# Merge stage: one 512-column operand for both halves of an activation chunk, GpSimd merging

## The diff under test

The high and low halves of an activation chunk lie side by side (`X_pair`, `Y_pair`), so that one product reads both as 512 columns. In the merge stage a `w_hi` tile meets both halves in one product of 512 columns into a whole PSUM bank, and the `w_lo` tile meets the high half in one of 256 columns that is added to the bank's first half. The two halves of each bank are then added by a VectorE reduction into SBUF, from where ScalarE takes the sigmoids. The attention side uses the four banks of `S`, the pool side the four of `G`. The last sum of a turn and its split into `M_hi` and `M_lo` are done by GpSimd. The last projection takes its four column blocks in the banks of `S` and `G`, each pair once.

```diff
+O_BANK = [2, 3, 0, 1]
 IN2_TURNED = [2, 4, 4, 4, 4, 4, 4, 4, 4]
 
...
     fifth = []
     for n in range(4):
-        fifth += block("w_out_2", n * NW, NW, ALL, "M", n % 2)
+        fifth += block("w_out_2", n * NW, NW, ALL, "M", O_BANK[n])
     return {"P1": first, "P3": third, "P5": fifth}
 
 
@@ -279,10 +280,10 @@
 stage("P3", 65, "yp0", A=1, D=2)
 stage("P3", 71, "inb8", A=1)
 stage("P3", 71, "yp1", A=1, D=2)
-stage("P4", 7, "gate_a", A=1)
-stage("P4", 15, "gate_p", A=1)
-stage("P4", 19, "br_a", D=1)
-stage("P4", 23, "br_p", A=1, D=3)
+stage("P4", 7, "gate_a", A=1, D=1)
+stage("P4", 15, "gate_p", A=1, D=1)
+stage("P4", 19, "br_a", D=2)
+stage("P4", 23, "br_p", D=2, G=3)
 for _n in range(4):
     stage("P5", 8 * _n + 7, f"o{_n}", A=2, D=1 if _n < 3 else 3)
 stage("P5", 31, "fin", D=8, G=1)
@@ -348,8 +349,8 @@
         w_lo, at = put("w_lo", at, [P, SPLIT, SUB, NW], f32r)
         x, at = put("x_res", at, [P, NT, D_MODEL])
         X_AT = at
-        x_hi, at = put("X_hi", at, [P, KC, TOK], f32r)
-        x_lo, at = put("X_lo", at, [P, KC, TOK], f32r)
+        x_pair, at = put("X_pair", at, [P, KC, 2, TOK], f32r)
+        x_hi, x_lo = x_pair[:, :, 0, :], x_pair[:, :, 1, :]
         mats, at = put("mats", at, [P, 8, P])
         vecs, at = put("vecs_sb", at, [P, V_COLS])
         stat, at = put("stat", at, [P, 96])
...
         Y_AT = (room - 64 - 32 * KB) // 32 * 32
-        y_hi, _ = put("Y_hi", Y_AT, [P, KC, TOK], f32r)
-        y_lo, _ = put("Y_lo", Y_AT + 16 * KB, [P, KC, TOK], f32r)
+        y_pair, _ = put("Y_pair", Y_AT, [P, KC, 2, TOK], f32r)
+        y_hi, y_lo = y_pair[:, :, 0, :], y_pair[:, :, 1, :]
...
         pool_edge, _ = put("pool_edge", AR + 10 * KB, [P, 4, 2, PAD])
 
-        sig, _ = put("sig", AR, [P, 2, 4, TOK])
+        sig, at = put("sig", AR, [P, 2, 4, TOK])
+        br, _ = put("br", at, [P, 4, TOK])
         m_hi, at = put("M_hi", AR + 16 * KB, [P, KC, TOK], f32r)
         m_lo, at = put("M_lo", at, [P, KC, TOK], f32r)
...
         OPER = {"X": (x_hi, x_lo), "Y": (y_hi, y_lo), "M": (m_hi, m_lo)}
+        PAIR = {"X": x_pair, "Y": y_pair}
+
+
+        def token_bank(bank, tt):
+
+            return G[:, bank, tt, :] if bank < 2 else S[:, 2 * (bank - 2) + tt, :]
+
+        S_BANKS = [S[:, k, :] for k in range(4)]
+        G_BANKS = [G[:, k // 2, k % 2, :] for k in range(4)]
 
 
         raw_in = [sem(f"raw_in{k}") for k in range(RAW)]
@@ -614,9 +625,23 @@
                     for tt in range(NT):
                         tok = slice(P * tt, P * (tt + 1))
                         for k, (a, w) in enumerate(((hi, w_hi), (hi, w_lo), (lo, w_hi))):
-                            ins = nc.tensor.matmul(G[:, bank, tt, 0:n], a[:, c0 + c, tok], w[:, s % SPLIT, c, 0:n],
+                            ins = nc.tensor.matmul(token_bank(bank, tt)[:, 0:n], a[:, c0 + c, tok], w[:, s % SPLIT, c, 0:n],
                                                    start=first and c == 0 and k == 0,
                                                    stop=last and c == SUB - 1 and k == 2)
+                ins.then_inc(used, 1)
+
+            def gemm_pair(s, loop, slot, lhs, c0, banks, first, last):
+
+                pe.wait_ge(lo_ready, count(s, loop, 1))
+                both = PAIR[lhs]
+                for c in range(SUB):
+                    for j, bank in enumerate(banks):
+                        cut = slice(P * j, P * (j + 1))
+                        nc.tensor.matmul(bank, w_hi[:, s % SPLIT, c, cut],
+                                         both[:, c0 + c, :, :].rearrange("p a q -> p (a q)"),
+                                         start=first and c == 0, stop=False, skip_group_check=True)
+                        ins = nc.tensor.matmul(bank[:, 0:TOK], w_lo[:, s % SPLIT, c, cut], both[:, c0 + c, 0, :],
+                                               start=False, stop=last and c == SUB - 1, skip_group_check=True)
                 ins.then_inc(used, 1)
 
             def warm_up(n):
@@ -647,12 +672,9 @@
                     need("P3", 8 * b, "A", done("A", f"inb{b - 2}"))
             for k in range(8):
                 need("P3", k, "D", step("D", "h2_T0", 4 + 2 * k + 2) if k < 4 else done("D", f"h2_T{k - 3}"))
-            need("P5", 0, "D", done("D", "br_a", QUARTERS - 1))
-            need("P5", 6, "D", done("D", "br_p", QUARTERS - 1))
-            need("P5", 16, "A", done("A", "o0"))
-            need("P5", 16, "D", done("D", "o0"))
-            need("P5", 24, "A", done("A", "o1"))
-            need("P5", 24, "D", done("D", "o1"))
+            need("P5", 0, "G", done("G", "br_p", QUARTERS - 2))
+            need("P5", 0, "D", step("D", "br_a", 1, QUARTERS - 1))
+            need("P5", 6, "G", done("G", "br_p", QUARTERS - 1))
 
             def loop_waits(phase, s, i):
...
@@ -671,18 +693,15 @@
                     if b in (6, 7) and s % 8 == 0:
                         pe.wait_ge(dve_side, step("D", f"down{b - 6}", 2, i))
                 else:
-                    after7, after8 = (done("A", "yp1") - done("A", n) for n in ("inb7", "inb8"))
                     if s == 0:
-                        pe.wait_ge(dve_side, i * TURN["P4"]["D"] + step("D", "gate_a", 0) - 3)
-                        pe.wait_ge(act_side, i * TURN["P4"]["A"] + step("A", "gate_a", 0) - after7)
+                        pe.wait_ge(dve_side, i * TURN["P4"]["D"] + step("D", "br_a", 1) - TURN["P4"]["D"])
                     if s == 8:
-                        pe.wait_ge(dve_side, i * TURN["P4"]["D"] + step("D", "gate_a", 0) - 2)
-                        pe.wait_ge(act_side, i * TURN["P4"]["A"] + step("A", "gate_a", 0) - after8)
+                        pe.wait_ge(dve_side, i * TURN["P4"]["D"] + step("D", "br_p", 1) - TURN["P4"]["D"])
+                        pe.wait_ge(act_side, i * TURN["P4"]["A"] + step("A", "gate_a", 0) - (done("A", "yp1") - done("A", "inb8")))
                     if s == 16:
-                        pe.wait_ge(act_side, done("A", "gate_a", i))
-                        pe.wait_ge(dve_side, step("D", "br_a", 0, i))
+                        pe.wait_ge(dve_side, done("D", "gate_a", i))
                     if s == 20:
-                        pe.wait_ge(act_side, done("A", "gate_p", i))
+                        pe.wait_ge(dve_side, done("D", "gate_p", i))
 
             def main(s, loop, slot, phase=None, i=None, local=None):
                 if loop is None:
@@ -703,7 +722,7 @@
                     else:
                         b, p, last, lhs = (local - 16) // 4, local % 4, 3, "X"
                         c0 = 8 * b
-                    gemm(s, loop, slot, (lhs, c0 + SUB * p, b, NW, p == 0, p == last), 4)
+                    gemm_pair(s, loop, slot, lhs, c0 + SUB * p, (S_BANKS, G_BANKS)[b], p == 0, p == last)
 
             def turn_chunks(name, src, chunks, i=None, gain=None):
 
...
                                          ACT.Copy).then_inc(act_side, 1)
                 elif name in ("gate_a", "gate_p"):
                     k = 0 if name == "gate_a" else 1
-                    act.wait_ge(used, count(PHASE["P4"][0], (i, MERGE_SUBS), 8 * (k + 1)))
+                    act.wait_ge(dve_side, done("D", name, i))
                     for c in range(4):
-                        ins = nc.scalar.activation(sig[:, k, c, :], G[:, k, c // 2, TOK * (c % 2):TOK * (c % 2 + 1)], ACT.Sigmoid,
+                        ins = nc.scalar.activation(sig[:, k, c, :], sig[:, k, c, :], ACT.Sigmoid,
                                                    bias=vecs[:, bass.ds(i * 4 + V_MER + KC * k + c, 1)])
                     ins.then_inc(act_side, 1)
-                elif name == "br_p":
-                    act.wait_ge(dve_side, step("D", name, 2, i))
-                    nc.scalar.activation(m_hi[:, bass.ds(i * 4, 4), :], sig[:, 0, :, :], ACT.Copy).then_inc(act_side, 1)
                 elif name[0] == "o":
                     n = int(name[1:])
                     act.wait_ge(used, PHASE["P5"][0] + 8 * (n + 1))
                     for tt in range(NT):
-                        nc.scalar.activation(sq[:, tt, :], G[:, n % 2, tt, :], ACT.Square, scale=D_MODEL ** -0.5,
+                        nc.scalar.activation(sq[:, tt, :], token_bank(O_BANK[n], tt), ACT.Square, scale=D_MODEL ** -0.5,
                                              accum_out=stat[:, 48 + 4 * tt + n:49 + 4 * tt + n]).then_inc(act_side, 1)
                 else:
...
+
+            def add_halves(dst, four):
+
+                banks = four[:, :, :].rearrange("p b (h q) -> p b q h", h=2) if four is S else \
+                    four[:, :, :, :].rearrange("p a b (h q) -> p (a b) q h", h=2)
+                return nc.vector.tensor_reduce(dst, banks, axis=AX.X, op=ALU.add)
...
                     dve.wait_ge(act_side, done("A", name))
                     nc.vector.tensor_tensor(x_lo[:, c + n:c + n + 4, :], y[:, n:n + 4, :], x_hi[:, c + n:c + n + 4, :],
                                             ALU.subtract).then_inc(dve_side, 1)
-                elif name == "br_a":
```

(31 more changed lines are left out.)

## The computation

```python
g = jax.nn.sigmoid(h @ w_merge + b_merge)          # h: 256 x 2048, w_merge: 2048 x 4096
g_a, g_p = jnp.split(g, N_BRANCHES, axis=-1)
merged = g_a * (y_a @ w_br_attn) + g_p * (y_p @ w_br_pool)   # y_a, y_p: 256 x 1024 each
o = merged @ w_out
return x + gate[:, None] * rmsnorm_2(o, post_g)
```

## The kernel as it stood

| | before |
|---|---|
| time, median of 3 runs | 1746.46 us |
| time of the profiled execution | 1746.34 us |
| its span in the trace | 1744.5 us |
| mean granted clock of TensorE | 0.995 of full speed |
| TensorE matmul busy | 1714.7 us, 98% of the span |
| VectorE busy | 1050.4 us, 60% |
| ScalarE busy | 833.7 us, 48% |
| GpSimd busy | 25.3 us, 1% |
| HBM traffic over the span | 206 GB/s |

### Profiler output for the unedited kernel

One profiled execution on the slowest core, in us unless ns is written; L12 is line 12 of the kernel. 1 busy time (PEld: TensorE's weight loads), 2 busy tenths in 40 slices (PEclk: granted clock), 3 DMA queues, 4 the chain that ended last, 5 costly groups with the idle time before them and its releaser, 6 DMA issues. The chain is left out here.

```text
span 1744.5 us, 29334 instructions
## 1 busy us (share of the span) xinstructions
PE 1714.7 (98%) x11197; PEld 1550.1 (89%) x11197; DVE 1050.4 (60%) x1096; ACT 833.7 (48%) x1079; POOL 25.3 (1%) x41
## 2 busy tenths in 40 slices
PE   9999999999999999999999999999999999999997
PEld 6888888789988899889987998799989999999985
DVE  4544536456667667766776667775565545545554
ACT  6446564454444444444454444554434444444442
POOL 1000000010000000000000000000000000000000
PEclk9999999999999999999999999999999999999998
DMA  8542544466777677767777677765445555555562
GB/s 306 182 145 79 180 149 152 157 212 236 263 256 265 215 263 265 262 237 251 253 261 264 237 253 264 260 199 178 157 158 178 186 189 184 182 187 184 172 205 70
DMA packets 170552, 361.73 MB, mean 207 GB/s; under 512 B 10891, under 2 KB 15307, under 8 KB 170192
## 3 DMA queue, kind: packets, MB, share of 16 engines
q1 hardware_dynamic: 168416, 352.63, 60.4%
q0 software_dynamic: 2032, 7.58, 1.3%
HBM read 358.01 MB, written 2.15 MB: 206 GB/s over the span
## 5 line engine op out<-in xcount | busy, mean ns | idle before, releaser
L1192 DVE TENSOR_TENSOR w_lo<-raw,w_hi 128x1024 fp32r<-128x1024 f32 (+2 forms) x576 | 690.5, 1209 | 533.4 <-ACT w_hi L950 530.8
L950 ACT ACTIVATE w_hi<-raw 128x1024 fp32r<-128x1024 f32 (+2 forms) x576 | 596.2, 1046 | 605.5 <-PE G L600 344.8
L600 PE MATMUL G<-Y_hi,w_hi 128*128 128x256 f32 x2080 | 586.2, 282 | 7.2 <-issue 6.2
L600 PE MATMUL G<-Y_hi,w_lo 128*128 128x256 f32 x2080 | 583.4, 280 | 0.0
L600 PE MATMUL G<-Y_lo,w_hi 128*128 128x256 f32 x2080 | 581.9, 280 | 0.0
L600 PEld LDWEIGHTS G<-Y_hi,w_hi 128*128 128x128 f32 x2080 | 392.5, 189 | 10.9 <-issue 9.6
L600 PEld LDWEIGHTS G<-Y_lo,w_hi 128*128 128x128 f32 x2080 | 392.4, 189 | 1.1 <-issue 1.0
L600 PEld LDWEIGHTS G<-Y_hi,w_lo 128*128 128x128 f32 x2080 | 392.3, 189 | 0.0
L617 PE MATMUL G<-w_hi,X_hi 128*128 128x512 f32 (+2 forms) x992 | 384.2, 387 | 1.5 <-DVE w_lo L1192 1.0
L617 PE MATMUL G<-w_hi,X_lo 128*128 128x512 f32 (+2 forms) x992 | 379.7, 383 | 0.0
L617 PE MATMUL G<-w_lo,X_hi 128*128 128x512 f32 (+2 forms) x992 | 379.6, 383 | 0.0
(11 more groups left out here) (264 smaller groups left out, 1018.3 us busy)
## 6 DMA issues: line engine op xcount, KB each, us to landing
raw<-in_w_in SPq DMA_DIRECT2D x144, 512.0 KB, 4.4
raw<-in_w_mlp_in SPq DMA_DIRECT2D x128, 512.0 KB, 6.1
raw<-in_w_mlp_out SPq DMA_DIRECT2D x128, 512.0 KB, 6.7
ada_w<-in_w_ada SPq DMA_DIRECT2D x64, 768.0 KB, 4.3
raw<-in_w_out SPq DMA_DIRECT2D x64, 512.0 KB, 4.6
raw<-in_w_merge SPq DMA_DIRECT2D x64, 512.0 KB, 4.5
raw<-in_w_branch_attn SPq DMA_DIRECT2D x16, 512.0 KB, 4.6
raw<-in_w_branch_pool SPq DMA_DIRECT2D x16, 512.0 KB, 5.5
```

The costliest lines, as they stand in the source:

```text
L600: ins = nc.tensor.matmul(G[:, bank, j // 2, TOK * (j % 2):TOK * (j % 2 + 1)], w[:, s % SPLIT, c, cut], a[:, c0 + c, :], start=first and c ...
L950: nc.scalar.activation(w_hi[:, s % SPLIT, :, 0:n], raw[:, k, :, 0:n], ACT.Copy).then_inc(hi_ready, 1)
L1192: nc.vector.tensor_tensor(w_lo[:, s % SPLIT, :, 0:n], raw[:, k, :, 0:n], w_hi[:, s % SPLIT, :, 0:n], ALU.subtract).then_inc(lo_ready, 1)
```

## On the chip

The edit hardly moved the run time (-0.46%).

The kernel takes 1737.75 us after the change, median of 5 runs (1736.15 to 1739.01), and 1746.46 us before, median of the 5 runs beside them; the ratio is 0.9954, 95% interval 0.9942 to 0.9965, which is 6 to 10 us less. The profiled execution took 1737.71 us, with a span of 1735.9 us against 1744.5.

What follows compares the result with a forecast made beforehand. The prediction took TensorE to bound the merge stage; cheaper pairs would save 8.0 to 10.2 us, taken as 8.5 off 1746.5 us, with the added work off the path: 1738.0 us, range 1733.5 to 1744.5.

Steps and rivals of the forecast that it cites:

- this mechanism: Merge stage, bound by TensorE: the same columns streamed in 16 products a chunk, eight of 512 and eight of 256.
- The price of a pair: Merge stage: 226.7 + 118.5 = 345.2 ns against 355.5, or 346.7 against 360; 8.5 us less taken over 768 pairs.
- The mean of a later turn (118.5 ns): Merge stage before the change: 2.844 us a chunk, 118.5 ns for each of its 24 products.
- The stated span of 8.0 to 10.2 us for this term: Merge stage: time saved over 8 x 96 = 768 pairs, all on the path that sets the end.
- The slack at the gates: Gate hand-over: reduction, four sigmoids, copy and subtraction take 6.6 us against three prepared chunks' 8.3 us; slack 1.6 us.
- the way to a slower kernel that rested on 4.9 us for it: Gate reduction at half rate, GpSimd holding VectorE up: eight hand-overs starve TensorE 2 us each, 1754 us; slower 0.09.
- some 12 us for GpSimd's last merge: Before the last projection's seventh chunk: about 16 us after the branch products, some 12 left after VectorE's 3.7; operations unpriced.
- The danger that it named, GpSimd holding VectorE up: Gate hand-overs: with the reduction at 4.9 us, this would starve TensorE by 2 us at each of eight.
- GpSimd's work off the path: Merge stage: added work is off the path that sets the end if it fits.

## Afterwards

### Why the prediction was right in its total, and where its terms were off

**The main cause.** TensorE bounds the merge stage and each of its products costs more than its columns: with X as the operand one of 256 columns took 120 ns, one of 512 in the last projection 226.7, so 256 columns more cost 106.7 ns and about 13 ns stand beside them. The change streams the same columns in 16 products and weight loads a chunk in place of 24. The prediction named this mechanism, and it held. The stage took 272.35 us before and 266.0 us after, and with the three products put back alone the kernel went from 1737.75 to 1744.24 us and a turn from 66.57 to 68.27 us. 68.27 us is the later turns' length before the change, too. In the ratio to the kernel before that is 0.9954 against 0.9992, five sixths of the gain; it could be had only because GpSimd took the merge, as told below. Which share the products have in it and which the weight loads, whose number falls with theirs, no run parts.

**The price of a pair.** The prediction took the long product at 226.7 ns and the short one at 118.5 to 120 ns, from rows at which each stood among its like, and expected 8.5 us. This is the term that was mis-sized. A pair takes 346.7 ns everywhere (the long product 228.5 to 230 ns), the upper end, while three short products took 350 ns in the gates of the first turn, 353.4 in those of the later ones and 360 in the branches. So the saving is 3.3, 6.8 and 13.3 ns a pair. The gates give 3.0 us in 64 chunks and the branches 3.4 us in 32; the stage gives 6.35 us. With the pair kept in the branches alone a turn took 67.43 us, which splits the 1.70 us in two nearly equal halves. The mean of a later turn (118.5 ns) was right; the pair's second price was the one to take with it: 768 x (355.5 - 346.7) ns = 6.8 us, less 0.4 us as the first turn was that much shorter than the others before the change. The stated span of 8.0 to 10.2 us for this term thus missed the measured 6.35 us: its lower end is 7.9 by its own figures, and its upper end held for the branches alone.

**The place of X.** In the kernel before, with the branch products reading Y in place of X, a turn took 67.20 us. The pair's 66.57 is 0.63 us less than that; the other 1.07 of the 1.70 us, more than half of the gain, are what three short products lose around X in its place and the pair does not. The prediction's single mean could not show this.

**Why the total still came out at 1738.** The predicted 1738.0 us and the measured 1737.75 us agree more closely than the terms. Of the 8.6 us between the two profiled spans, 1.7 us are one stretch of 3.4 us at 1.2 GHz, in the layer before, that the run before had and the run after had not. Five runs of the kernel before had a median of 1746.46 us, 21 later ones 1745.26. The interval of the ratio, 6 to 10 us, just holds 6.35 as it holds 8.7. So the closeness of the total is luck; the direction and the cause are not.

**The slack at the gates.** The prediction gave the chain of reduction, sigmoids, copy and subtraction 6.6 us of 8.3, 1.6 us of slack. The reduction was sized well, 2.29 us for an estimated 2.45, so the way to a slower kernel that rested on 4.9 us for it did not come up. But a chain on ScalarE from the changed kernel shows what the sum left out:

```profile
1395.23 1.28 ACT L1184 ACT_TABLE_LOAD   x1 [4.20 <-DVE sig L1253]
1396.52 1.71 ACT L1184 ACTIVATE sig<-sig,vecs_sb 128x256 f32<-128x256 f32 x4
1398.14 1.04 ACT L969 ACTIVATE w_hi<-raw 128x1024 fp32r<-128x1024 f32 x1
```

The table load for the sigmoid, 1.28 us, stands in the chain. It stood there before the change as well, between the last gate product and the sigmoids:

```profile
1394.77 1.28 ACT L1165 ACT_TABLE_LOAD   x1 [1.82 <-PE G L600]
```

Now it comes behind the reduction. VectorE starts the low half at 1399.22 and is done by 1400.45; TensorE's first product with it starts here:

```profile
1400.86 0.39 PE L640 MATMUL G<-Y_pair,w_hi 128*128 128x512 f32 x1
```

So 0.4 us were left, not 1.6. The Trainium skill, "ScalarE: Activation LUTs", section "What ACT_TABLE_LOAD costs", gives about 1283 ns for the load, and the trace agrees with its 1.28 us. The forecast that no wait would come of it held by a quarter of the margin it claimed.

**GpSimd.** The prediction left some 12 us for GpSimd's last merge and had no price. It took 8.6 us from 1640.57 to the end of `M_lo` at 1649.2, about 3.7 us ahead of the seventh chunk of the last projection. The danger that it named, GpSimd holding VectorE up, is real: three splits a turn took 3.43, 2.05 and 3.43 us for 1.23, and each ended 1.08 us after the GpSimd instruction beside it, as if it did its work only then. They ran in a stretch in which VectorE had only splits to do, and TensorE waited for none. The Trainium skill, "SBUF — State Buffer", section "Who interferes with whom", says that a VectorE instruction with two SBUF inputs contends with a GpSimd one that reads SBUF; this trace agrees.

**What it didn't see: GpSimd's part is needed.** The prediction put GpSimd's work off the path and asked only if it was done in time; it didn't ask what VectorE and ScalarE would do with it. With the adding and splitting put back on them and the pair kept, the kernel took 1744.03 us: the next low half came 9.6 us after the reduction began, where three chunks last 8.3, and TensorE waited 1.5 us a turn. With both undone it took 1750.76 us, slower than before the change: a later turn took 69.87 us for 68.27, with a wait of 1.3 us for the low half that stands behind the reduction. So the three parts are worth, in ratios to the kernel before and to about 0.001 each: the pair -0.0037, GpSimd's merge -0.0035, and what the pair requires, the reductions above all with the layout and the banks, +0.0026.

### What to carry to other kernels

Where TensorE is bound by a row of short products with a weight load for each, merging two that share a weight tile saves time though the columns are the same, here 3.3, 6.8 or 13.3 ns by the pace of the short products; so price the merged form by a row in which it stands as it will stand, and both forms at every place of their operands. Then follow the chain from the last product to the next prepared weight tile, with table loads and the copies that wait behind it in the same queue: three chunks of 2.8 us were 8.3 us of time, of which 0.4 us were left at one spot and -1.3 us would have been at another. A slow engine with nothing to do can take work worth 8.6 us of its time a turn to save the kernel 1.8 us (a turn of 66.57 us for 68.33), and even slow one of them without harm, if that falls in idle time.

### What the runs showed of the hardware

- A product of 256 columns costs 116.7, 117.8 or 120.0 ns, start to start, with a weight load for each; one of 512 costs 226.7 ns among its like and 228.5 to 230 ns between short ones. Between 120.0 and 226.7 ns lie 106.7, which is 256 columns at one a cycle of 2.4 GHz; by that the columns alone are 106.7 and 213.3 ns. In the pair the two products cost 26.7 ns beside their columns, 13.3 ns each on average, whichever place they read.
- With the same content, an operand in one place of SBUF took 120 ns and in another 116.7 ns a product. Letting the branch chunks read the faster place took 1.07 us off a turn. The pair costs 346.7 ns with either operand.
- GpSimd took 3.3 us for an addition and 3.2 us for a subtraction of 128 x 1024 elements in float32 with VectorE active beside it, and 1.8 us for a copy with rounding; VectorE takes 1.23 us for the first two. Where a VectorE split ran as such an addition or subtraction began, GpSimd's ended 2.26 to 2.27 us after the end of that split (1444.16 against 1441.90), and the next split ended 1.08 us after GpSimd's; so the two seem to take turns. No run had GpSimd alone.
- Stretches of 3.4 us at half clock came once or twice ahead of the last product in each profiled run, at some of the same four places (near 188, 588, 771 and 953 us); ahead of the one at 588 us TensorE had started 6 products from 582 to 586 us, where a busy 4 us hold some 34. The changed kernel started 8 there and had the full clock at 588 us, so a lull does not tell by itself that a stretch follows. Each costs 1.7 us, and a change of 0.1% can't be told from one of them in a single run by its time alone.
